# Streaming half the columns in two products of each inversion level, with the subtraction in two instructions

**Profile.** One profiled execution on the slowest core, in us unless ns is written; L12 is line 12 of the kernel. 1 busy time (PEld: TensorE's weight loads), 2 busy tenths in 40 slices (PEclk: granted clock), 3 DMA queues, 4 the chain that ended last, 5 costly groups with the idle time before them and its releaser, 6 DMA issues.

```text
span 720.5 us, 12831 instructions
## 1 busy us (share of the span) xinstructions
PE 644.8 (89%) x4674; PEld 463.6 (64%) x4675; DVE 355.3 (49%) x705; ACT 200.9 (28%) x419; POOL 129.0 (18%) x226
## 2 busy tenths in 40 slices
PE   5998999999979998999999999787887799789885
PEld 4998998889869888894455655343343455455431
DVE  4657686879987748645765551111111112111237
ACT  6464366531432351234021201111111111101114
POOL 0010010200530010040011235311122223223110
PEclk9999999999989999999999979999999999999996
DMA  9232333233090000005961168999999999989836
GB/s 280 64 90 60 87 88 88 60 89 71 6 365 10 1 1 1 2 1 190 346 210 58 65 253 310 411 411 413 416 415 414 407 409 412 415 347 395 323 108 268
DMA packets 74792, 150.60 MB, mean 209 GB/s; under 512 B 14964, under 2 KB 51144, under 8 KB 66543
## 3 DMA queue, kind: packets, MB, share of 16 engines
q1 hardware_dynamic: 69167, 141.28, 53.1%
q0 software_dynamic: 5568, 8.54, 3.3%
HBM read 140.90 MB, written 18.20 MB: 221 GB/s over the span
## 4 chain that ended last, share of the span: by engine, by line
PE 68%; DMA 18%; DVE 8%; issue 2%; ACT 2%; SPq 0%; POOLq 0%; DVEq 0%; POOL 0%; ACTq 0%
PE ps L1899 21%; DMA wd<-w_down 17%; PE ps L2255 14%; PE ps L1994 8%; PE ps L2086 7%; DVE XX L1581 2%; PE ps L2207 2%; PE ps L2277 1%; PE ps L2296 1%; PE ps L2176 1%; PE ps L1912 1%; PE ps L1848 1%; DMA yk<-expert_rows 1%; PE ps L1988 1%; PE ps L2064 1%
## 5 line engine op out<-in xcount | busy, mean ns | idle before, releaser
L2255 PE MATMUL ps<-gu,xT 128*64 128x256 f32 x992 | 123.0, 392 | 35.2 <-DMA wd<-w_down 32.2
L1899 PE MATMUL ps<-hhi,whi 128*128 128x256 f32 (+1 forms) x416 | 121.1, 291 | 3.4 <-DVE wlo L1281 1.8
L2255 PEld LDWEIGHTS ps<-gu,xT 128*64 128x64 f32 x992 | 68.8, 139 | 85.4 <-issue 36.8
L1899 PE MATMUL ps<-hlo,whi 128*128 128x256 f32 (+1 forms) x416 | 118.8, 286 | 0.0
L1899 PE MATMUL ps<-hhi,wlo 128*128 128x256 f32 (+1 forms) x416 | 118.8, 286 | 0.0
L1760 DVE SCALAR_TENSOR_TENSOR gact<-gth,ps 128x128 f32<-128x128 f32 x32 | 9.2, 288 | 156.5 <-ACT gth L1013 156.5
L1899 PEld LDWEIGHTS ps<-hhi,whi 128*128 128x128 f32 x416 | 79.7, 192 | 7.9 <-issue 4.6
L1899 PEld LDWEIGHTS ps<-hhi,wlo 128*128 128x128 f32 x416 | 80.1, 192 | 0.0
L1899 PEld LDWEIGHTS ps<-hlo,whi 128*128 128x128 f32 x416 | 79.8, 192 | 0.0
L2255 PE MATMUL ps<-wd,aT 128*64 128x512 f32 x248 | 59.4, 600 | 0.0
L2086 PE MATMUL ps<-wout,yT 128*128 128x512 f32 x128 | 59.1, 602 | 0.0
(11 more groups left out here) (405 smaller groups left out, 979.9 us busy)
## 6 DMA issues: line engine op xcount, KB each, us to landing
gu<-w_gate SPq DMA_DIRECT2D x31, 1024.0 KB, 11.3
gu<-w_up SPq DMA_DIRECT2D x31, 1024.0 KB, 14.4
wd<-w_down SPq DMA_DIRECT2D x31, 1024.0 KB, 17.2
wraw<-w_in SPq DMA_DIRECT2D x26, 512.0 KB, 3.8
wout<-w_out SPq DMA_DIRECT2D x1, 4096.0 KB
yk<-expert_rows SPq DMA_DIRECT2D x8, 512.0 KB, 6.9
x<-x_prompt SPq DMA_DIRECT2D x4, 512.0 KB, 7.1
s<-state_delta SPq DMA_DIRECT2D x4, 512.0 KB, 6.2
```

The costliest lines, as they stand in the source:

```text
L1899: last = mm(ps[:, 2 * (n % 2) + half, 0:hi - lo], weights[:, c, :], h[:, c, lo:hi], start=c == 0 and j == 0, stop=c == KT - 1 and j == len ...
L2255: last = mm(ps[g * CAP:(g + 1) * CAP, bank, 0:width], left(c), right(c, g), start=c == 0, stop=c == steps - 1)
```

**Old kernel.**

| what | before |
|---|---|
| time, median of 3 runs | 720.11 us |
| profiled execution, its span | 720.5 us |
| PE busy | 644.8 us (89%) |
| PEld busy | 463.6 us (64%) |
| DVE busy | 355.3 us (49%) |
| ACT busy | 200.9 us (28%) |
| chain that ended last, by engine | PE 68%, DMA 18%, DVE 8%, issue 2%, ACT 2% |
| chain, L1994 (the products of the inversion) | 8% |
| chain, XX L1581 (the subtraction) | 2% |

**Task.**

```python
a_mat = bb[..., :, None] * kk * jnp.exp(jnp.where(strict, diff, -jnp.inf))
rhs = jnp.concatenate([vb * bb[..., None], kb * (bb * jnp.exp(G))[..., None]], axis=-1)
sol = lax.linalg.triangular_solve(a_mat, rhs, left_side=True, lower=True, unit_diagonal=True)
u, w = sol[..., :DV], sol[..., DV:]
...
v_new = u_c - jnp.einsum('bhck,bhkv->bhcv', w_c, s)
```

**Change tried.** The second product of a level (the correction of the inverse) now streams, and writes to PSUM packed, only the 64 columns of even blocks, and the third (the correction of the transpose) only those of odd blocks. VectorE subtracts each correction, 256 columns for four chunks, in an instruction of its own, into every other block of XX. Each of the two has its own semaphores: XT1_done and X_ready for the inverse, TX_done and XT_ready for the transpose. The first product of the next level waits for X_ready alone, its other products for XT_ready. The weights of all products stay as they were, and the number of products too. Some semaphores are merged to make room (g1_in into ident_in, s0_in into rows_in, wr_in into small_in, ds_row, ds_rowed and ds_spread into ds_prod, ds_act and ds_vec).

```diff
+        def alternate(ap, n, odd):
+
+            return ap.rearrange("p (b two m) -> p b two m", two=2, m=1 << n)[:, :, odd, :]
+
+        def packed(ap, n):
+
+            return ap.rearrange("p (b m) -> p b m", m=1 << n)
...
                     for z, h, B in pairs:
-                        vec.wait_ge(T2_done, both(z, (LEVELS - 1) * hp + n))
                         if n < LEVELS - 1:
-                            xx, new = XX[z][:, :, :, :].rearrange("p x a b -> p x (a b)"), ps[:, B:B + 2, :]
-                        else:
-                            xx, new = XX[z][:, 1].rearrange("p a b -> p (a b)"), ps[:, B + 1, :]
-                        tt(xx, xx, new, ALU.subtract).then_inc(X_ready, 1)
+                            vec.wait_ge(XT1_done, both(z, (LEVELS - 2) * hp + n))
+                            grown = alternate(XX[z][:, 0].rearrange("p a b -> p (a b)"), n, 0)
+                            tt(grown, grown, packed(ps[:, B, 0:SEQ // 2], n), ALU.subtract).then_inc(X_ready, 1)
+                        vec.wait_ge(TX_done, both(z, (LEVELS - 1) * hp + n))
+                        grown = alternate(XX[z][:, 1].rearrange("p a b -> p (a b)"), n, 1)
+                        tt(grown, grown, packed(ps[:, B + 1, 0:SEQ // 2], n), ALU.subtract).then_inc(XT_ready, 1)
...
+            def four_halves(bank, left, right, n, odd):
+                for i in range(TT):
+                    last = mm(packed(ps[:, bank, i * P // 2:(i + 1) * P // 2], n), left(i), alternate(right(i), n, odd),
+                              start=True, stop=True)
                 return last
...
                         if n > 1:
-                            pe.wait_ge(X_ready, both(z, before - 1))
+                            pe.wait_ge(X_ready, both(z, (LEVELS - 2) * hp + n - 1))
                         four_products(B + 2, lambda i: BT[z][n % 2][:, i, :], lambda i: XX[z][:, 0, i, :]).then_inc(T1_done, 1)
                     beside_level(hp, n)
                     for z, h, B in pairs:
                         pe.wait_ge(T1_ready, both(z, before))
                         if n == 1:
                             pe.wait_ge(rows_scaled, both(z, 3 * hp + 3, 3))
+                        else:
+                            pe.wait_ge(XT_ready, both(z, before - 1))
                         if n < LEVELS - 1:
-                            four_products(B, lambda i: XX[z][:, 1, i, :], lambda i: t1[z][:, i, :])
-                        four_products(B + 1, lambda i: t1[z][:, i, :], lambda i: XX[z][:, 1, i, :]).then_inc(T2_done, 1)
+                            four_halves(B, lambda i: XX[z][:, 1, i, :], lambda i: t1[z][:, i, :], n, 0).then_inc(XT1_done, 1)
+                        four_halves(B + 1, lambda i: t1[z][:, i, :], lambda i: XX[z][:, 1, i, :], n, 1).then_inc(TX_done, 1)
                 for z, h, B in pairs:
-                    pe.wait_ge(X_ready, both(z, (LEVELS - 1) * (hp + 1)))
+                    pe.wait_ge(XT_ready, both(z, (LEVELS - 1) * (hp + 1)))
```

More of the change, by code:

```diff
@@ L360, in build @@
         x_in = [sem(f"x_in{i}") for i in range(NT)]
-        g1_in = sem("g1_in")
         ident_in, consts_in, rows_in, small_in = sem("ident_in"), sem("consts_in"), sem("rows_in"), sem("small_in")
@@ L396, in build @@
             sem("kb_ready"), sem("scored"), sem("rows_done"), sem("A_ready"), sem("rows_scaled"))
-        XT0_ready, X0_done, X0_ready, BT_ready, T1_done, T1_ready, T2_done, X_ready = (
-            sem("XT0_ready"), sem("X0_done"), sem("X0_ready"), sem("BT_ready"), sem("T1_done"), sem("T1_ready"),
-            sem("T2_done"), sem("X_ready"))
+        XT0_ready, X0_done, X0_ready, BT_ready, T1_done, T1_ready = (
+            sem("XT0_ready"), sem("X0_done"), sem("X0_ready"), sem("BT_ready"), sem("T1_done"), sem("T1_ready"))
+        XT1_done, X_ready, TX_done, XT_ready = sem("XT1_done"), sem("X_ready"), sem("TX_done"), sem("XT_ready")
         wT_done, wT_ready, vn_done, vn_ready, S_done, S_ready, o_done, o_ready = (
@@ L403, in build @@
         finals_out = sem("finals_out")
-        s0_in, wout_in = sem("s0_in"), sem("wout_in")
-        ds_vec, ds_prod, ds_act, ds_row, ds_rowed, ds_spread = (
-            sem("ds_vec"), sem("ds_prod"), sem("ds_act"), sem("ds_row"), sem("ds_rowed"), sem("ds_spread"))
+        wout_in = sem("wout_in")
+        ds_vec, ds_prod, ds_act = sem("ds_vec"), sem("ds_prod"), sem("ds_act")
         s0_decayed, s0_outer, s0_ready = sem("s0_decayed"), sem("s0_outer"), sem("s0_ready")
@@ L429, in build @@
         fin_added, fin_ready, fin_summed = sem("fin_added"), sem("fin_ready"), sem("fin_summed")
-        wr_in, cleared = sem("wr_in"), sem("cleared")
+        cleared = sem("cleared")
         block = ctx.enter_context(nc.Block())
@@ L518, in _ @@
             sp.dma_start(cst[:, C_ID:C_ID + P], A["consts"][:, C_ID:C_ID + P]).then_inc(ident_in, 16)
-            sp.dma_start(g1r[:, :], A["norm1_g"].rearrange("o (c p) -> (o c) p", p=P)).then_inc(g1_in, 16)
+            sp.dma_start(g1r[:, :], A["norm1_g"].rearrange("o (c p) -> (o c) p", p=P)).then_inc(ident_in, 16)
             load_tokens(1)
@@ L549, in _ @@
             w_router = A["w_router"][0]
-            sp.dma_start(wr[:, :, 0:NG], A["w_group"].rearrange("o (c p) g -> (o p) c g", p=P)).then_inc(wr_in, 16)
+            sp.dma_start(wr[:, :, 0:NG], A["w_group"].rearrange("o (c p) g -> (o p) c g", p=P)).then_inc(small_in, 16)
             for g in range(NG):
                 sp.dma_start(wr[:, :, NG + g * EG:NG + (g + 1) * EG], w_router[g].rearrange("(c p) e -> p c e", p=P)).then_inc(
-                    wr_in, 16)
+                    small_in, 16)
             sp.wait_ge(cleared, 5)
@@ L560, in _ @@
             for h in range(H):
-                sp.dma_start(s0[:, h], A["state_delta"][0, :, h].rearrange("b k v -> k b v")).then_inc(s0_in, 16)
+                sp.dma_start(s0[:, h], A["state_delta"][0, :, h].rearrange("b k v -> k b v")).then_inc(rows_in, 16)
             sp.dma_start(wout[:, :, :], A["w_out"].rearrange("o (k p) d -> (o p) k d", p=P)).then_inc(wout_in, 16)
@@ L912, in _ @@
             square_output(1)
-            act.wait_ge(ds_row, 1)
-            copy(srow[:, :, :].rearrange("p a b -> p (a b)"), ps[:, 4, 0:2 * P], ACT.Copy).then_inc(ds_rowed, 1)
+            act.wait_ge(ds_prod, 4)
+            copy(srow[:, :, :].rearrange("p a b -> p (a b)"), ps[:, 4, 0:2 * P], ACT.Copy).then_inc(ds_act, 1)
             square_output(2)
@@ L1266, in scale_identity @@
                 if i == 0:
-                    vec.wait_ge(ident_in, 16)
+                    vec.wait_ge(ident_in, 2 * 16)
                 nc.vector.tensor_scalar(diag[i][0:n, 0:n], ident[0:n, 0:n], rstd[0:n, i:i + 1], None, ALU.mult).then_inc(diag_ready, 1)
@@ L1595, in _ @@
                         ins.then_inc(S_ready, 1)
-            vec.wait_ge(ds_rowed, 1)
+            vec.wait_ge(ds_act, 5)
             tt(vnd[:, :, :], srow[:, 0, :].unsqueeze(1).broadcast_to([P, NS, P]), bcast(cst[:, C_PICK:C_PICK + NS], P),
-               ALU.mult).then_inc(ds_spread, 1)
+               ALU.mult).then_inc(ds_vec, 1)
             vec.wait_ge(oroot_ready, 1)
@@ L1620, in _ @@
             vec.wait_ge(wout_in, 48)
-            vec.wait_ge(wr_in, (1 + NG) * 16)
+            vec.wait_ge(small_in, (4 + 1 + NG) * 16)
             vec.wait_ge(rows_turned, 7)
@@ L1924, in spread_norm @@
                 last.then_inc(norms_spread, 1)
-            pe.wait_ge(ident_in, 16)
-            pe.wait_ge(g1_in, 16)
+            pe.wait_ge(ident_in, 2 * 16)
             turn(ps[:, 3, 0:KT], g1r[:, :], ident[0:KT, 0:KT]).then_inc(h_turned, 1)
@@ L1985, in beside_level @@
                         pe.wait_ge(small_saved, 2)
-                        pe.wait_ge(s0_in, H * 16)
+                        pe.wait_ge(rows_in, (8 + H) * 16)
                     for j in range(6 * (n - 1), min(6 * n, H * NS)):
@@ L1994, in four_products @@
                     last = mm(ps[:, bank, i * P:(i + 1) * P], left(i), right(i), start=True, stop=True)
+                return last
+            def four_halves(bank, left, right, n, odd):
+                for i in range(TT):
+                    last = mm(packed(ps[:, bank, i * P // 2:(i + 1) * P // 2], n), left(i), alternate(right(i), n, odd),
+                              start=True, stop=True)
                 return last
@@ L2102, in _ @@
                 last = turn(ps[:, 4, j * P:(j + 1) * P], sbp[:, j, :, :].rearrange("p h b -> p (h b)"), ident)
-            last.then_inc(ds_row, 1)
+            last.then_inc(ds_prod, 1)
             for n in range(H):
@@ L2124, in _ @@
             pe.wait_ge(onorm_ready, 1)
-            pe.wait_ge(ds_rowed, 1)
+            pe.wait_ge(ds_act, 5)
             for n in range(H):
@@ L2145, in outer @@
                 if half == 0:
-                    pe.wait_ge(ds_spread, 1)
+                    pe.wait_ge(ds_vec, 9)
                     pe.wait_ge(states_ready, 5)
```

**After the run.** The kernel now needs 0.74% more time.

The change made the kernel slower by less than one per cent: 727.79 us against 721.09 us (medians of 8 runs each), ratio 1.0074, 95% interval 1.0040 to 1.0109. The other seven run from 723.49 to 732.02 us, the eight of before from 718.95 to 724.15 us. The profiled execution has a span of 723.7 us against 720.5 us.

What follows compares the result with a forecast made beforehand. Inversion bound by TensorE at its weight loads' pace, plus waits for the subtraction. Saving 6.8 - 0.3 + 0.4, about 7 us, all passed to the end, gave 713.2 us; range 710.5 to 717.5 us.

Steps and rivals of the forecast that it cites:

- the halved columns: In the inversion's products, streaming 64 columns instead of 128 gains nothing: weight loads keep the step at 0.11 us.
- a lower clock because fewer columns are streamed: Slower case, chance 0.06: batches take 1.78 us; a quarter at that pace costs 16 us against 7 saved, 729 us.
- 72 batches of eight instructions: Batch count behind the slower case: a quarter of the 72 at 1.78 us each costs 16 us.
- The wait: TensorE's ten waits for the subtraction in the inversion, 5.0 us in all, go; about 7 us gained in sum.
- 6.8 us of starts: In the inversion, z = 1 products begin 1.57 us after z = 0, needing 0.89: 0.68 us lost, ten times.
- a copy that would then come last: First pass: the copy of t1 for z = 0 ends last, giving back some 0.05 us per level, 0.3 us.
- the shorter last subtraction: At the end of each inversion pass, the shorter last subtraction may return 0.2 us, 0.4 us in the sum.
- The two subtractions take 0.42 us each: VectorE's subtraction of 256 columns should take about 0.42 us, against 0.69 us for 512 and 1.22 us for 1,024.
- The way to the end: The inversion is on the chain to the end, so all of the about 7 us passes through: 713.2 us.

**Why the prediction was wrong.**

The prediction was 713.2 us, faster with a chance of 0.86; the kernel became 0.74% slower.

**The main cause: TensorE's clock fell to its lower level in the second inversion pass.** With the change the granted clock there was 0.50 to 0.64 from 272 to 304 us, against 1.00 before, although PE was busy without a break in those 32 us. The pass took 58.70 us. With only the two changed products of that pass streaming 128 columns again, the clock stayed at 1.00, the pass took 45.74 us and the kernel 714.86 us (ratio to before 0.9905). So the lower clock cost 13.0 us, against 3.75 us won in the first pass and 4.20 us (49.93 to 45.73) that would have been won in the second: 13.0 - 3.75 - 4.20 = 5.0 us, and the timed ratio of 1.0074 is 5.3 us of 721. It is not a matter of the one profiled execution: over the whole kernel the mean granted clock was 0.934 to 0.949 in all eight timed runs of the change, and 0.961 to 0.971 in the six with 128 columns in that pass.

**The step that failed** was to take the halved columns as neutral. That nothing comes from streaming 64 columns instead of 128 holds at a given clock: the first pass takes 39.13 us with 64 columns and with 128. But in the second pass the halved columns also brought the clock down. The prediction named this, a lower clock because fewer columns are streamed, as its one way to end slower, sized at 16 us against the 13.0 us measured, and gave the slower outcome a chance of 0.06. (It counted 72 batches of eight instructions where the profile's rows make 68, since the last level has one product fewer; a quarter of 68 would have been 15 us.) Its error was in that weight. It had a sign that it passed over: in the second pass each of the first five levels already holds 12 instructions of 2 columns beside 48 of 128, so after the change 32 of 60 instructions stream 64 columns, 12 stream 2, and 16 stream 128. The first pass has none of the 2-column ones. That it should have weighed more can be said only afterwards: none of the rows read ahead of the prediction shows the clock falling.

**What told it apart.** When only the 12 sample products of a level were widened from 2 to 128 columns, with the 64-column products kept, the clock stayed at 1.00 and the kernel took 713.73 us (ratio to before 0.9878). With 128 columns in the first pass alone the clock fell as with the change (729.31 us, ratio 1.0113). So it takes the 64-column and the 2-column products together within the second pass. It is not the columns of the first pass, not the merged semaphores (all these kernels have them), and not the denser schedule: with 128 columns in both passes TensorE was just as dense and held 1.00. The changed products also read every other block of their operand instead of all columns side by side. That alone does not lower the clock either, since it was kept when the sample products were widened; but no run streams 64 columns side by side, so what the stride adds to the narrowness was not separated.

**The wait.** Removing the wait for the subtraction was forecast to give about 7 us over both passes (6.8 us of starts, less 0.3 for a copy that would then come last, plus 0.4 for the shorter last subtraction). It gives 3.75 + 4.20 = 7.95 us wherever the clock holds, and 1.02% of 722.14 us, 7.4 us, in the time with 128 columns in both passes (714.33 us, ratio 0.9898). The two subtractions take 0.42 us each, as estimated, and no wait for them is left; no wait for the copy appears among TensorE's waits either. This part of the reasoning was right, within about 1 us.

**The way to the end.** It was taken that all of it reaches the end. From the end of the second pass to the end of the span it is 403.6 us before, 402.7 us with the change, and 404.1 to 406.3 us in the four other kernels, single executions all. The timed runs bear it out more closely: between the change (ratio 1.0074) and 128 columns in the second pass alone (0.9905) lie 1.69%, 12.2 us, and the passes differ by 13.0 us. So nearly all of it reaches the end.

The Trainium skill, "TensorE: Matmul & The Clock Gate", section "LDWEIGHTS (loading the stationary operand)", puts the time of a weight load down to its columns divided by 1.2 GHz, by which 128 columns take an estimated 107 ns. The 0.11 us step of the trace at the upper clock agrees, with 2, 64 and 128 moving columns alike; at the lower clock the step was 0.21 us (eight loads 1.83 us, twelve 2.68 us), which that formula, stated without the clock's level, does not give. The Trainium skill, on the same page, section "Why this matters for your kernels", names idle gaps as what to avoid against throughput drops within a kernel; here the clock fell with PE at 8.00 us busy in 8, so in this case the absence of gaps was not enough.

**What to carry to other kernels.**

When a run of products moves at the pace of its weight loads (here the same 0.11 us for 2, 64 or 128 columns), cutting moving columns saves no time and can cost the clock; look first at how few columns the same stretch already streams. If the clock does fall in such a stretch, try widening the narrow products with surplus columns: here it cost nothing (45.73 us for the pass, as with 128 columns in the changed products) and turned 0.74% slower into 1.2% faster. Take the wait and the columns apart when a change bundles them: the split subtraction, with its earlier release of half a result, was the whole gain, and the halved columns gave nothing. How much of that gain came from the earlier release and how much from the shorter instructions was not separated.

**What the runs showed of the hardware that was not expected.**

TensorE's granted clock went to 0.50 in a stretch where its busy share was full and its longest wait within the levels was 0.4 us; PE busy in the profile is therefore no proof that the clock will hold. Within the pass it came back and fell again (0.78 in 280 to 284 us, then 0.50; with 128 columns in the first pass alone 0.56, 1.00 and 0.58 in three neighbouring stretches of 8 us), and with the change it was 1.00 from 304 us to the end of the pass, through the same mixture of products. So the mixture makes the fall possible, without fixing when it comes or how long it lasts. Whether that is also why the change's times scatter is not shown: two runs with the same mean clock of 0.940 took 725.24 and 732.02 us. Why the mixture of 64 and 2 columns loses the clock where either alone keeps it was not taken further.
